# Expert loop of a PEER layer: the sixth row dot product behind the next supergroup's gating, and all four first dense dot products ahead of the gate build

## The diff under test

In each turn of the loop VectorE takes the sixth dot product behind the first part of the next supergroup's gating, and the sixth weighed sum behind the last part; ScalarE weighs the sixth dot product behind the third and fourth gelu. Ahead of the loop, the first two U blocks get a place of their own over `x1`, so that they are loaded before the queries end, and all four dense dot products of supergroup 0 stand ahead of the gate build, with the splits of supergroup 1's first block. The attention block no longer ends with ScalarE's waits for its stores; SyncE takes these at the start of the next block, and GpSimd's first low parts wait for the normed attention (`dve_an`) and not for the kept one (`dve_pn`).

```diff
                     last_stage_b(H - 1)
-                    act.wait_ge(ml_stored, 16 * H + 1)
-                    act.wait_ge(at_stored, 16 * H + 1)
-                    act.wait_ge(s_astore, 16 * H + 1)
...
-                    pool.wait_ge(dve_pn, 4 * H)
+                    pool.wait_ge(dve_an, H)
...
+        FR = over("FR", "x1", [P, GROUP, KT, P])
+        FL = over("FL", "x1", [P, GROUP, KT, P], f32r)
+        FH = over("FH", "x1", [P, GROUP, KT, P], f32r, skip=4 * GROUP * KT * P)
+
+        def u_place(m, j):
+
+            return (FR, FL, FH) if isinstance(m, int) and m == 0 and j < GROUP else (UR, UL, UH)
...
                 def _(sp):
+                    sp.wait_ge(ml_stored, 16 * H + 1)
+                    sp.wait_ge(at_stored, 16 * H + 1)
                     mix_rows(sp, 1, H - 1, H)
...
+                    sp.wait_ge(s_spill, 16 * LT)
+                    u_block(sp, 0, 0); u_block(sp, 0, 1)
                     sp.wait_ge(s_qpe, 2 * PH)
                     sp.wait_ge(s_xl, 1)
-                    u_block(sp, 0, 0); u_block(sp, 0, 1)
-                    def u_next(j):
-                        sp.wait_ge(s_pa, j + 1)
-                        u_block(sp, (j + 2) // SUPER, (j + 2) % SUPER)
-
-                    u_next(0); u_next(1)
+                    for j in range(GROUP):
+                        sp.wait_ge(s_uh, j + 1)
+                        u_block(sp, 0, GROUP + j)
+                    for j in range(2):
+                        sp.wait_ge(s_pa, GROUP + j + 1)
+                        u_block(sp, 1, j)
...
-                    dense_dots(pe, 0, 0); dense_dots(pe, 0, 1)
+                    for j in range(SUPER):
+                        dense_dots(pe, 0, j)
                     pe.wait_ge(s_pairs, 1)
...
-                    with pe.Fori(0, 2) as r:
-                        gate_tokens(r)
-                    dense_dots(pe, 0, 2)
-                    with pe.Fori(2, 4) as r:
-                        gate_tokens(r)
-                    dense_dots(pe, 0, 3)
-                    with pe.Fori(4, GROUNDS) as r:
+                    with pe.Fori(0, GROUNDS) as r:
                         gate_tokens(r)
...
                     for j in range(SUPER):
                         u_low(pool, 0, j)
+                    u_low(pool, 1, 0)
                     for c in range(GCHUNKS):
                         pool.wait_ge(s_gev, 4 * c + 6)
                         pool.sem_inc(s_passed)
                         pool.tensor_copy(GB[:, c, :, :], GS[:, c % 2, 0:SUPER, :]).then_inc(s_g0, 1)
-                    u_low(pool, 1, 0)
...
-                    with act.Fori(3, PH) as m:
+                    with act.Fori(3, PH - 1) as m:
                         keep_queries(m); gate_exps(m - 1); keep_scores(m)
                     u_high(act, 0, 0); u_high(act, 0, 1)
+                    keep_queries(PH - 1); gate_exps(PH - 2); keep_scores(PH - 1)
+                    u_high(act, 0, 2); u_high(act, 0, 3); u_high(act, 1, 0)
                     gate_exps(PH - 1)
-                    u_high(act, 0, 2)
-                    dense_gelu(act, 0, 0); dense_gelu(act, 0, 1)
-                    u_high(act, 0, 3)
+                    for j in range(SUPER):
+                        dense_gelu(act, 0, j)
...
-                    u_high(act, 1, 0)
                     for j in range(8):
                         if j + 2 < 8:
                             weigh(GROUNDS - 1, j + 2)
-                        if j == 7:
+                        if j == 6:
                             act.wait_ge(s_xm, 16 * 3 * XSLOTS)
-                            v_high(act, 0, 0)
+                        if j >= 6:
+                            v_high(act, 0, j - 6)
                         keep_tokens(GROUNDS - 1, j)
-                    v_high(act, 0, 1)
-                    dense_gelu(act, 0, 2); dense_gelu(act, 0, 3)
...
-                        weigh(4); weigh(5)
+                        weigh(4)
                         if more:
                             dense_gelu(act, s + 1, 2); keep_high(s + 1, 0); keep_high(s + 1, 1); dense_gelu(act, s + 1, 3)
-                            if more2: u_high(act, s + 2, 0)
+                        weigh(5)
+                        if more2: u_high(act, s + 2, 0)
...
-                        row(4); dot(5)
+                        row(4)
                         adds(s, 3); gate_first(s + 1)
+                        dot(5)
+                        gate_last(s + 1)
                         row(5)
-                        gate_last(s + 1)
                         if more2: u_low(dve, s + 2, 0)
```

More of the change, by code:

```diff
@@ L1272, in program @@
         s_pa, s_ge = sem("dense_dots"), sem("dense_gelu")
+        FR = over("FR", "x1", [P, GROUP, KT, P])
[3 more added lines that the diff above has]
+            return (FR, FL, FH) if isinstance(m, int) and m == 0 and j < GROUP else (UR, UL, UH)
         def u_block(sp, m, j):
-            sp.dma_start(UR[:, j % 2, :, :], peer_ut[SUPER * m + j]).then_inc(s_ut[j % 2], 16)
+            raw, low, high = u_place(m, j)
+            sp.dma_start(raw[:, j % 2, :, :], peer_ut[SUPER * m + j]).then_inc(s_ut[j % 2], 16)
         def u_high(act, m, j):
+            raw, low, high = u_place(m, j)
             act.wait_ge(s_ut[j % 2], 16 * (2 * m + j // 2) + 16)
-            act.activation(UH[:, j % 2, :, :], UR[:, j % 2, :, :], ACT.Copy).then_inc(s_uh, 1)
+            act.activation(high[:, j % 2, :, :], raw[:, j % 2, :, :], ACT.Copy).then_inc(s_uh, 1)
         def u_low(eng, m, j):
+            raw, low, high = u_place(m, j)
             eng.wait_ge(s_uh, SUPER * m + j + 1)
-            eng.tensor_tensor(UL[:, j % 2, :, :], UR[:, j % 2, :, :], UH[:, j % 2, :, :].bitcast(f32), ALU.subtract).then_inc(s_ul, 1)
+            eng.tensor_tensor(low[:, j % 2, :, :], raw[:, j % 2, :, :], high[:, j % 2, :, :].bitcast(f32), ALU.subtract).then_inc(s_ul, 1)
         VR = over("VR", "ring_place", [P, SLOTS, GROUP, CHUNK], skip=8 * GROUP * D)
@@ L1307, in dense_dots @@
             dst = PS[:, DBANK[j], 0:DTOK]
+            raw, low, high = u_place(m, j)
             for k in range(KT):
-                pe.matmul(dst, UH[:, j % 2, k, :], xh[:, k, :], start=(k == 0), stop=False)
-                pe.matmul(dst, UH[:, j % 2, k, :], xl[:, k, :], start=False, stop=False)
-                last = pe.matmul(dst, UL[:, j % 2, k, :], xh[:, k, :], start=False, stop=(k == KT - 1))
+                pe.matmul(dst, high[:, j % 2, k, :], xh[:, k, :], start=(k == 0), stop=False)
+                pe.matmul(dst, high[:, j % 2, k, :], xl[:, k, :], start=False, stop=False)
+                last = pe.matmul(dst, low[:, j % 2, k, :], xh[:, k, :], start=False, stop=(k == KT - 1))
             last.then_inc(s_pa, 1)
@@ L1368, in _ @@
                     rows = vec_dram.rearrange("a (q c) -> (a q) c", c=P)
+                    sp.wait_ge(s_astore, 16 * H + 1)
                     sp.dma_start(rowR[0:4 * REST, :], rows).then_inc(s_ld3, 16)
@@ L1430, in chunk_out @@
                                      GS[:, s, :, :].rearrange("p (n b) t -> p n (b t)", b=SUPER)).then_inc(s_gst[s], 16)
[L1432 to L1438, removed]
+                    with sp.Fori(0, GROUNDS) as r:
+                        for s in range(2):
+                            chunk_out(r, s)
                 @block.tensor
@@ L1514, in _ @@
                         for t in range(DT):
-                            last = pe.transpose(PS[:, 5 + q, t * P:(t + 1) * P], pairs[:, t, q, :], ident)
+                            last = pe.transpose(PS[:, 2 + q, t * P:(t + 1) * P], pairs[:, t, q, :], ident)
                     last.then_inc(s_prpe, 1)
                     pe.wait_ge(s_prev, 1)
-                    with pe.Fori(0, 2) as r:
-                        gate_tokens(r)
-                    dense_dots(pe, 0, 2)
-                    with pe.Fori(2, 4) as r:
-                        gate_tokens(r)
-                    dense_dots(pe, 0, 3)
-                    with pe.Fori(4, GROUNDS) as r:
+                    with pe.Fori(0, GROUNDS) as r:
                         gate_tokens(r)
@@ L1610, in _ @@
                     act.activation(g2c[:], cols[:, 3 * KT:4 * KT], ACT.Copy)
-                    with act.Fori(3, PH) as m:
+                    with act.Fori(3, PH - 1) as m:
                         keep_queries(m); gate_exps(m - 1); keep_scores(m)
                     u_high(act, 0, 0); u_high(act, 0, 1)
+                    keep_queries(PH - 1); gate_exps(PH - 2); keep_scores(PH - 1)
+                    u_high(act, 0, 2); u_high(act, 0, 3); u_high(act, 1, 0)
                     gate_exps(PH - 1)
-                    u_high(act, 0, 2)
-                    dense_gelu(act, 0, 0); dense_gelu(act, 0, 1)
-                    u_high(act, 0, 3)
+                    for j in range(SUPER):
+                        dense_gelu(act, 0, j)
                     act.wait_ge(s_prpe, 1)
-                    act.activation(pairT[:, 0:2, :], PS[:, 5:7, 0:DTOK], ACT.Copy, scale=KSCALE)
```

(3 more changed lines are left out.)

## The program it belongs to

```python
def peer_ffn(h, lp):
    q = (h @ lp['peer_wq']).reshape(b, t, PEER_HEADS, PEER_DQ)          # 8 heads of 256
    s1 = einsum('bthd,hkd->bthk', q[..., :half], keys[0])               # 128 keys a half
    s2 = einsum('bthd,hkd->bthk', q[..., half:], keys[1])
    v1, i1 = top_k(s1, 16); v2, i2 = top_k(s2, 16)
    top_s, pos = top_k(all 256 sums v1 + v2, 16)
    eidx = take_along_axis(i1 * 128 + i2, pos)                          # of 16384 experts
    gates = softmax(top_s)
    # 128 experts a token:
    act = einsum('td,ted->te', x, u_tab[eidx])
    act = gelu(act) * gates
    return einsum('te,ted->td', act, v_tab[eidx])
```

## Where the time went without the edit

| | us |
|---|---|
| median of 3 runs | 3721.85 |
| profiled execution: its own time | 3727.28 |
| profiled execution: span | 3725.5 |
| TensorE busy | 3526.4 (95%) |
| VectorE busy | 2829.4 (76%) |
| ScalarE busy | 1174.0 (32%) |
| GpSimd busy | 1175.4 (32%) |

### Profiler output for the unedited kernel

One profiled execution on the slowest core, in us unless ns is written; L12 is line 12 of the kernel. 1 busy time (PEld: TensorE's weight loads), 2 busy tenths in 40 slices (PEclk: granted clock), 3 DMA queues, 4 the chain that ended last, 5 costly groups with the idle time before them and its releaser, 6 DMA issues.

```text
span 3725.5 us, 58886 instructions
## 1 busy us (share of the span) xinstructions
PE 3526.4 (95%) x20872; PEld 3100.7 (83%) x20872; DVE 2829.4 (76%) x3747; ACT 1174.0 (32%) x1917; POOL 1175.4 (32%) x1002
## 2 busy tenths in 40 slices
PE   7999999999996999987899999999999999999997
PEld 3687888888885774446799999999999999999996
DVE  2555665665667114989799999999999999999998
ACT  1222322321322212118633333333333333333331
POOL 1344444444442533101222222222222222222230
PEclk9999999999998998999999999999999999999998
DMA  9433333333333522215899999999999999999996
GB/s 387 150 125 121 121 119 129 119 121 124 119 126 139 194 99 102 79 68 170 282 368 376 364 382 370 365 377 368 376 369 366 375 366 380 371 365 373 375 370 245
DMA packets 229404, 949.47 MB, mean 255 GB/s; under 512 B 21882, under 2 KB 63450, under 8 KB 153954
## 3 DMA queue, kind: packets, MB, share of 16 engines
q1 hardware_dynamic: 171730, 541.85, 40.0%
q0 software_dynamic: 55296, 402.68, 27.7%
q10 hardware_dynamic: 2320, 4.23, 0.3%
HBM read 913.93 MB, written 33.62 MB: 254 GB/s over the span
## 4 chain that ended last, share of the span: by engine, by line
DVE 19%; DVEq 19%; issue 7%; ACT 4%; PE 2%; DMA 0%; ACTq 0%; SPq 0%
DVEq L2125 17%; DVE Ub L2123 7%; DVE acc_r L2134 3%; ACT UH L1279 3%; DVE UL L1283 3%; DVE VL L1303 2%; DVE acc_x L2134 1%; DVE GB L2082 1%; DVEq L2102 1%; ACT AHa L2024 1%; ACT coef L2032 0%; ACT coef L2030 0%; DVE AL L2086 0%; DMA VR<-peer_vt 0%; PE PS L1964 0%
## 5 line engine op out<-in xcount | busy, mean ns | idle before, releaser
L1965 PE MATMUL PS<-AL,VH 128*128 128x320 f32 x2048 | 642.6, 314 | 0.0
L1309 PE MATMUL PS<-xh,UH 128*128 128x320 f32 x2048 | 633.5, 309 | 9.6 <-POOL UL L1283 9.6
L1310 PE MATMUL PS<-xl,UH 128*128 128x320 f32 x2048 | 633.8, 309 | 0.0
L1311 PE MATMUL PS<-xh,UL 128*128 128x320 f32 x2048 | 633.6, 309 | 0.0
L1917 POOL DMA_INDIRECT Vb<-peer_v,stage x192 | 239.1, 1245 | 779.9 <-DVE acc_r L2134 516.2
L395 PE MATMUL PS<-hH,WH 128*128 128x512 f32 (+1 forms) x1312 | 480.5, 366 | 3.1 <-POOL WL L847 2.0
L396 PE MATMUL PS<-hL,WH 128*128 128x512 f32 (+1 forms) x1312 | 462.2, 352 | 0.0
L397 PE MATMUL PS<-hH,WL 128*128 128x512 f32 (+1 forms) x1312 | 461.9, 352 | 0.0
L1964 PE MATMUL PS<-AHa,VH 128*128 128x320 f32 x1024 | 326.6, 319 | 72.4 <-DVE AL L2086 55.7
L1917 POOL DMA_INDIRECT Ub<-peer_u,stage x192 | 218.8, 1139 | 557.5 <-DVE Ub L2123 511.7
L1309 PEld LDWEIGHTS PS<-xh,UH 128*128 128x128 f32 x2048 | 385.4, 188 | 9.8 <-issue 9.8
(11 more groups left out here) (341 smaller groups left out, 7176.6 us busy)
## 6 DMA issues: line engine op xcount, KB each, us to landing
UR<-peer_ut SPq DMA_DIRECT2D x128, 1024.0 KB
VR<-peer_vt SPq DMA_DIRECT2D x256, 512.0 KB
AW<-wada SPq DMA_DIRECT2D x128, 512.0 KB, 3.5
WR<-wseq SPq DMA_DIRECT2D x224, 256.0 KB, 2.6
wr<-wmod SPq DMA_DIRECT2D x32, 1024.0 KB, 10.5
gates_dram<-GS SPq DMA_DIRECT2D x10, 2048.0 KB, 8.9
GB<-gates_dram SPq DMA_DIRECT2D x31, 640.0 KB
oR<-wout SPq DMA_DIRECT2D x32, 512.0 KB, 3.3
```

What stands on the lines that cost most here:

```text
L1309: pe.matmul(dst, UH[:, j % 2, k, :], xh[:, k, :], start=(k == 0), stop=False)
L1310: pe.matmul(dst, UH[:, j % 2, k, :], xl[:, k, :], start=False, stop=False)
L1311: last = pe.matmul(dst, UL[:, j % 2, k, :], xh[:, k, :], start=False, stop=(k == KT - 1))
L1965: pe.matmul(low, VH[:, slot, j, cols], AL[:, :, b, :], start=False, stop=False)
```

## Expected

VectorE was taken to pace the expert loop at 58.3 us a turn, with the gain lying before the loop. Terms: -9 - 4 - 3 + 2 = -14 us, so 3708 us, range 3694 to 3722.

## On the chip

Change in run time: -0.33%.

The changed kernel takes 3711.97 us (median of 6 runs, 3709.1 to 3713.17) where the kernel before takes 3723.69 us (6 runs beside it): ratio 0.9967, 95% interval 0.9957 to 0.9977, so 12 us less (9 to 16). The forecast was 3708 us.

A forecast was written before the change was run, and what follows sets the result against it.

The forecast's parts named there:

- The loop: "nothing": Expert loop: VectorE sets the 58.3 us turn with the same operations to do; no gain, plus or minus 6 us.
- The gating: -9 us: Gating rounds before the loop: VectorE's stops of 4.2 and 6.2 us go with all four dots ahead; about -9 us.
- The hand-over: -4 us: Hand-over to the loop: GpSimd's last subtraction and VectorE's slowed one beside it move ahead of the gating; about -4 us.
- The price in the top-16 search: +2 us: Ahead of gating: five subtractions slow VectorE's top-16 search, and last softmax exponentials stand behind a split; about +2 us.
- The end of the attention block: -3 us: Attention block's end: GpSimd's later start frees VectorE, and the block no longer ends on the stores; about -3 us.
- The way to slower: Expert loop: later sixth dot delays gathers, VectorE waits 1 us in about 30 turns; about 3738 us; chance of slower 0.11.

## Looking back

### Why the prediction came close, and where it missed

The time was forecast to fall by 14 us to 3708 us, and fell by 12, to 3711.97 us (ratio 0.9967, interval 0.9957 to 0.9977). The main cause: three parts, each worth 4 to 5 us by itself. Alone in the kernel before, the new order of the loop gave ratio 0.9989, the new end of the attention block 0.9987 and the moved dot products 0.9987, each with an interval of about 0.0009 either way: 4.1, 4.8 and 4.8 us, or about 1 to 8 us each. The prediction had put -11 of its -14 us on the moved dot products and nothing on the loop; that its sum came out near is luck, as its misses cancelled.

- **The loop: "nothing". Mis-sized.** That TensorE's 1.5 us a turn would bring nothing was right: its wait for the gated low parts (34.6 us in 1300) was replaced by one of 32.1 us for the low part of U, since VectorE sets the pace. That VectorE then has the same to do was not: behind the sixth dot product it stood for 0.28 us ahead of the additions and stands for 0.14 ahead of the gating. A turn fell from 58.25 to 58.12 us, and 30 turns from 1756.58 to 1753.29 us. With the old order put back the 30 turns took 1756.31 us, as before, and the time rose by about 5 us (0 to 10). TensorE's granted clock rose too, from 0.99 to 1.00 over 1300 us of the loop, but a turn at 0.97 took the same 58.25 us as turns at 1.00. Why the idle time depends on the next operation was not tried.
- **The gating: -9 us. About right.** With the third and fourth dense dot product out of it, the stops of 4.2 and 6.2 us went. The stage shortened by 10.5 us, from the pairs to the last gate tokens, of which 2.8 are the first mark, no longer slowed (0.96 us, not 3.79), and 7.7 the stops.
- **The hand-over: -4 us. Right by itself, but given back: the step that failed.** It took 4.9 us less. But the last store of the gate table had been covered by just that delay. Now the loop's first four gathers start 2.6 us after that store is issued and it lands after 19.9 us, not 8.9; VectorE stops for 13.7 us and the first turn is longer by 5 to 6 us. With the later three gathers held until the store had landed, the stop was 6.4 us and 3.2 us came back at the second turn; the rest turned into waits for rows and V.
- **The price in the top-16 search: +2 us. Mis-sized.** It was 7.8 us to the pairs, less the 2.8 of the first mark: 5 us. Three small operations with two inputs stood until GpSimd's subtraction ended, 10.4 us in all, where the kernel before lost only about 2.6 us to its one such stop. With the five subtractions left out the operations took 0.65, 0.23 and 0.23 us instead of 5.8, 1.3 and 4.4, and the stage was 8.0 us shorter. The Trainium skill, page "SBUF — State Buffer", section "SBUF: two separate sides", says that VectorE with two inputs from SBUF and GpSimd share a pair of ports, which whichever starts first holds for its whole instruction. The trace agrees: an operation begun at 1677.71 us ended at 1682.09, the subtraction begun at 1677.52 at 1682.02.
- **The end of the attention block: -3 us. About right.** Alone it gave 4.8 us (1 to 8). The normed product on VectorE took 0.69 us, not 2.82, and the output projection started 4.2 us earlier against the last softmax product. From that product to the first kept queries, profiles with the dot products unmoved took 236.4 us with the new end and 239.1 and 240.7 with the old, a gain of 2.7 to 4.3 us. With the dot products moved no gain is seen: 234.7 to 238.9 with the new end, 236.0 and 236.4 with the old. With this part put back in the changed kernel the ratio was 0.9995 (0.9985 to 1.0005), which against 0.9967 would make it 10 us (5 to 16); the two ranges overlap between 5 and 8 us, so its exact share stays open, and so does which of its two halves, the moved waits or GpSimd's later start, brings it: they were not run apart.
- **The way to slower: later gathers that make VectorE wait in each turn. It did not come.** VectorE's only waits over 30 us in 1300 us of the loop were those for the split of U, 35.4 us both before and after.

From the first kept queries to the loop's second turn the moved dot products are worth 2.0 us, by timing 4.8 (1 to 8). In these stages they won 15.4 us and gave back 13.5. The rest of the timed gain stays open: in the profile with this part alone the way from the last softmax product to the queries is 4.6 us shorter (236.00 us, not 240.65), in that of the changed kernel it is not shorter than with the dot products put back (236.73 against 236.43).

### What to carry to other kernels

Work moved off a full stretch must be followed to where it lands: here GpSimd's subtractions landed beside a search of small two-input operations, and a hand-over that came earlier ran into the store that it used to cover. In a loop paced by one engine, a wait that vanishes on another engine is worth nothing, but a tenth of a microsecond on the pacing engine counts once for every turn. Compare stages by their lengths, as the untouched code ahead of the change differed by up to 6 us between profiles.

### What the runs showed of the hardware

- The idle time behind VectorE's dot product with its drain differs with what follows: 0.28 us ahead of the additions of 1280 elements, 0.21 ahead of the low part of V, 0.14 ahead of the gating of 320.
- A 128x64 operation on VectorE took 4.38 us beside a GpSimd subtraction, while one-input searches of 128 elements beside another such subtraction took their usual 0.28 to 0.29 us.
- A 2 MB store that lands in 8.9 us by itself took 19.9 us with four gathers issued 2.6 us and more after it, and 12.5 us with one, issued 2.5 us after it.
